# The order of the expert tiles in the last stage of a decoder-layer kernel: four computed tiles, sixty stored, sixty-four computed

## The chip, the cores and the metric

One core of one Trainium2 chip. The metric is the device time of one execution in microseconds (us), the median of three runs. Of the core's engines, TensorE (PE) multiplies matrices, VectorE (DVE) and ScalarE (ACT) work on elements, GpSimd (POOL) issues gathers here, and SyncE (SP) issues the other loads.

## The reference

A decoder layer on 512 tokens of width 1024: RWKV-7 time mixing and dilated attention side by side, an output projection, then a product-key expert layer over 16384 experts. Each token has 8 heads x 16 experts with gates; the part that the last stage computes is

```python
def eval_block(args):
    xc, ec, gc = args
    u = u_tab[ec]
    act = jax.nn.gelu(jnp.einsum('cd,chkd->chk', xc, u), approximate=False)
    return jnp.einsum('chk,chkd->cd', act * gc, v_tab[ec])
```

followed by the residual and a final RMS norm.

## The kernel before

The kernel has several stages; the last one (`experts`) does the expert layer in two ways at once. For 384 of the 512 tokens (three blocks of 128) every expert is computed densely, 128 experts (one *tile*) at a time over 128 tiles: first layer (`hidden`: u times the normed tokens, 24 matmuls of 384 columns), gelu, times a gate matrix that is zero where an expert wasn't chosen, second layer (`outputs`: 18 matmuls of 512 columns, summed in PSUM over all tiles). Operands are split in a high and a low part, so that each product takes three passes (lines 203 to 205). For the last 128 tokens the 128 chosen experts are gathered row by row: a *step* i gathers u rows and does a dot on VectorE (L2126), and 24 steps (LAG) later gathers v rows and combines them into the result (L2139). A gather brings 128 rows.

Sixty tiles have their first layer done ahead, 30 in the routing stage and 30 at the start of the last one, and stored in HBM; I call them *stored*. The other 68 are *fresh*: first and second layer in the last loop. That loop runs over n = 0 to 127, on every engine in the same order. Before the change n below 68 is fresh and the rest stored. Per tile:

- SP (L1952 to L1959): every fourth tile the gates of the next four; u four fresh tiles ahead; v three tiles ahead, waiting for v_lo of an earlier tile; the stored hidden tile two ahead, into three buffers.
- ScalarE (L2066 to L2085): for a fresh tile gelu and the high part of a later u; then v_hi (L2080), which waits until PE has done with the tile two earlier, and a_hi (L2082).
- VectorE (L2147 to L2176): for a fresh tile u_lo (L2108); the dots of the tile; the product of hidden and gates (L2165), for a stored tile after its load landed; v_lo (L2169); a_lo (L2172); the combines.
- PE (L2263 to L2271): for a fresh tile its first layer, then the second layer of the tile before. It waits for v_lo and a_lo. The last two tiles' second layers are interleaved by token block.

How many steps have gone before tile n is in `steps_before`: 8/5 a tile over the fresh ones, 3/4 over the stored ones. POOL issues the gathers, three u and three v buffers deep. `tile_of` says which expert tile stands at place n. Then the tokens' results are normed and stored.

Of the kernel before, what the change touches and what calls it, by code (L numbers as in the profile page):

```python
# [26 lines left out]
ACT = mybir.ActivationFunctionType  # L27
# [18 lines left out]
NKEY = 128  # L46
# [9 lines left out]
TD = GT * P  # L56
SW = 64
NSW = TD // SW
NSEL = PH * TOPK
NEARLY = 30  # L60
NMID = 30
NAHEAD = NEARLY + NMID
NLATE = NKEY - NAHEAD
# [1751 lines left out]
def experts(nc, S, dram):  # L1815


    sem = S.sem
    UR, SB = RQ, len(ROUTE_TILES)
    VR = 4  # L1820
    GR, GN = 2, 4
    HR = 3
    GB = 3
    LAG = TOPK + 8
# [5 lines left out]
    with ExitStack() as ctx:  # L1830
        def sb(name, shape, dt=F32):
            return ctx.enter_context(nc.sbuf_tensor(name, shape, dt))
# [9 lines left out]
        with ExitStack() as building:  # L1842
            def sg(name, shape):
# [10 lines left out]
        act_g = sb("hidden", [P, 2, TD])  # L1854
# [13 lines left out]
        s_uhi, s_ulo, s_h, s_gelu, s_gated, s_ahi, s_alo = (sem("e_uhi"), sem("e_ulo"), sem("e_h"), sem("e_gelu"),  # L1868
                                                            sem("e_gated"), sem("e_ahi"), sem("e_alo"))
# [12 lines left out]
        v_rows = dram["v"].rearrange("i j d -> (i j) d")  # L1882
        tab = S.tab
        NH = NMID + NLATE

        def tile_of(n):

            return NAHEAD + n if n < NLATE else n - NLATE

        def out_bank(t, d):  # L1890
            return 2 + 2 * t + d

        def steps_before(n):

            if n <= NLATE:
                return n * 8 // 5
            return min(NLATE * 8 // 5 + (n - NLATE) * 3 // 4, NSEL + LAG)

        def low_done(m):

# [11 lines left out]
        @block.sync  # L1912
        def _(sp):
            def load_u(m):
                if m >= UR and m < NH:
                    if m - UR >= 2:
                        sp.wait_ge(*low_done(m - UR))
                    sp.dma_start(u_raw[:, (SB + m) % UR, :], dram["u_t"][:, NEARLY + m, :]).then_inc(
                        s_u[(SB + m) % UR], 16)

            def load_v(n):
                if n >= VR:
                    sp.wait_ge(s_vlo, n - VR + 1)
                sp.dma_start(v_raw[:, n % VR, :], dram["v"][:, tile_of(n), :]).then_inc(s_v[n % VR], 16)  # L1924

            def load_gates(g):
                if g >= GR:
                    sp.wait_ge(s_gated, GN * (g - GR + 1))
                j = tile_of(GN * g)
                sp.dma_start(gates[:, g % GR, :, :, :], dram["gates_in"][:, :, j:j + GN, :]).then_inc(s_g[g % GR], 16)  # L1930

            def load_hidden(n):
                m = n - NLATE
                if m >= HR:
                    sp.wait_ge(s_gated, n - HR + 1)
                sp.dma_start(ahead[:, m % HR, :], dram["hidden"][m]).then_inc(s_back[m % HR], 16)

            for r in range(NSTEP):
                if r % 2 == 1:
                    load_u(r // 2 + UR)  # L1940
            sp.wait_ge(s_used, NSTEP)
            for m in range(NSTEP // 2 + UR, NMID + UR):
                load_u(m)
                if m == NMID:
                    for n in range(VR - 1):
                        load_v(n)
            for e in range(2):
                written(sp, e)
            load_gates(0)
            for k in range(HR):  # L1950
                sp.wait_ge(s_store[k], 16 * len(range(k, NMID, HR)))
            for n in range(NKEY):  # L1952
                if n % GN == 0 and n + GN < NKEY:
                    load_gates(n // GN + 1)
                load_u(NMID + UR + n)
                if n + VR - 1 < NKEY:
                    load_v(n + VR - 1)
                if NLATE <= n + 2 < NKEY:
                    load_hidden(n + 2)  # L1959
            for i, t in enumerate((GT, *range(GT))):  # L1960
                for d in range(2):
                    w = slice(d * T, (d + 1) * T)
                    sp.wait_ge(s_sc, 2 * i + d + 1)
                    sp.dma_start(dram["out"][t * P:(t + 1) * P, w], S.h[:, t, w]).then_inc(s_out, 16)
            sp.wait_ge(s_out, 32 * TT)
# [32 lines left out]
        def _(act):  # L1998
            def split_u(m):
                if m < NH:  # L2000
                    act.wait_ge(s_u[(SB + m) % UR], 16 * ((SB + m) // UR + 1))
                    act.wait_ge(s_h, m - 1)
                    act.activation(u_hi[:, m % 2, :], u_raw[:, (SB + m) % UR, :], ACT.Copy).then_inc(s_uhi, 1)
# [48 lines left out]
            for r in range(NSTEP):  # L2052
# [3 lines left out]
                if r % 2 == 1:  # L2056
                    m = r // 2 + 1
# [6 lines left out]
                store(m)  # L2064
            dots = 0
            for n in range(NKEY):  # L2066
                if n < NLATE:
                    act.wait_ge(s_h, NMID + n + 1)
                    if n == 0:
                        written(act, 0)  # L2070
                    if n >= 2:
                        act.wait_ge(s_alo, n - 1)
                    act.activation(act_g[:, n % 2, :], S.ps[:, (NMID + n) % 2, 0:TD], ACT.Gelu).then_inc(s_gelu, 1)  # L2073
                    split_u(NMID + n + 2)
                act.wait_ge(s_v[n % VR], 16 * (n // VR + 1))
                if n == 0:
                    written(act, 1)
                if n >= 2:
                    act.wait_ge(s_o, n - 1)
                act.activation(v_hi[:, n % 2, :], v_raw[:, n % VR, :], ACT.Copy).then_inc(s_vhi, 1)  # L2080
                act.wait_ge(s_gated, n + 1)
                act.activation(a_hi[:, n % 2, :], act_g[:, n % 2, :], ACT.Copy).then_inc(s_ahi, 1)  # L2082
                while dots < NSEL // BATCH and steps_before(n + 1) >= BATCH * (dots + 1) + 2:
                    selected(dots)
                    dots += 1  # L2085
# [15 lines left out]
        def _(dve):  # L2101
            v = nc.vector

            def split_u(m):
                if m < NH:
                    dve.wait_ge(s_uhi, m - 1)
                    dve.wait_ge(s_h, m - 1)
                    v.tensor_tensor(u_lo[:, m % 2, :], u_raw[:, (SB + m) % UR, :], u_hi[:, m % 2, :].bitcast(F32),  # L2108
                                    ALU.subtract).then_inc(s_ulo, 1)
# [36 lines left out]
            written(dve, 0)  # L2146
            for n in range(NKEY):  # L2147
                p = n % 2
                if n < NLATE:
                    split_u(NMID + n + 1)  # L2150
                some = range(steps_before(n), steps_before(n + 1))
                for i in some:
                    if i < NSEL:
                        dot(i)
                if n < NLATE:
                    dve.wait_ge(s_gelu, NMID + n + 1)
                    hidden = act_g[:, p, :]
                else:
                    m = n - NLATE
                    dve.wait_ge(s_alo, n - 1)  # L2160
                    dve.wait_ge(s_back[m % HR], 16 * (m // HR + 1))
                    hidden = ahead[:, m % HR, :]
                g = n // GN
                dve.wait_ge(s_g[g % GR], 16 * (g // GR + 1))
                v.tensor_tensor(act_g[:, p, :].rearrange("p (s t) -> p s t", t=SW),  # L2165
                                hidden.rearrange("p (s t) -> p s t", t=SW), gates[:, g % GR, :, n % GN, :],
                                ALU.mult).then_inc(s_gated, 1)
                dve.wait_ge(s_vhi, n + 1)
                v.tensor_tensor(v_lo[:, p, :], v_raw[:, n % VR, :], v_hi[:, p, :].bitcast(F32),  # L2169
                                ALU.subtract).then_inc(s_vlo, 1)  # L2170
                dve.wait_ge(s_ahi, n + 1)
                v.tensor_tensor(a_lo[:, p, :], act_g[:, p, :], a_hi[:, p, :].bitcast(F32),  # L2172
                                ALU.subtract).then_inc(s_alo, 1)
                for i in some:
                    if i >= LAG:
                        combine(i - LAG)  # L2176
# [36 lines left out]
        def _(pe):  # L2213
            def hidden(m):
                if m >= 2:
                    pe.wait_ge(*low_done(m))
                    pe.wait_ge(s_gelu, m - 1)
                for k in range(KT):
                    w = slice(k * P, (k + 1) * P)
                    last = three_pass(nc, S.ps[:, m % 2, 0:TD], u_hi[:, m % 2, w], u_lo[:, m % 2, w],  # L2220
                                      S.xn_hi[:, k, 0:TD], S.xn_lo[:, k, 0:TD], k == 0, k == KT - 1)
                last.then_inc(s_h, 1)
# [38 lines left out]
            for m in range(NSTEP // 2 + 1, NMID):  # L2261
                hidden(m)
            for n in range(NKEY):  # L2263
                if n < NLATE:
                    hidden(NMID + n)
                if 0 < n < NKEY - 1:
                    outputs(n - 1)
            outputs(NKEY - 2, range(0, GT - 1))
# [158 lines left out]
```

## Time and profile before

| | us |
|---|---|
| median of three runs | 1736.76 (1733.96 to 1739.7) |
| profiled execution, its own time | 1737.52 |
| its span, first to last instruction | 1735.4 |
| PE busy | 1672.4 (96%) |
| VectorE busy | 1330.6 (77%) |
| ScalarE / POOL busy | 700.9 (40%) / 610.7 (35%) |

Matmuls are pipelined, so a busy PE is not PE at its peak; the pace of the last stage is read from the starts of the instructions that wait for PE. The DMA share is the busy share of the core's 16 DMA engines.

### The profile page before, as it was taken

To read this page: it belongs to the slowest core of one execution; us is meant where nothing else is said; L and a number is where in the kernel's file an instruction comes from. 1 tells how busy PE (TensorE), PEld (TensorE's weight loads), DVE (VectorE), ACT (ScalarE), POOL (GpSimd) and SP (SyncE) were. 2 spreads that over 40 slices of the span, in tenths; PEclk is the share of its full clock that TensorE was granted. 3 is DMA by queue.
4 is the path that set the end of the run, shared out by engine and by line. 5 is a ranking of instruction groups with operands and counts; after the bars stand their busy time and mean duration, and the time that the engine had idled before them with its cause. 6 is when DMAs were issued, how large, how long until landed. Compare 5 with 4: busy or idle time off the path is not lost.

```text
span 1735.4 us, 29171 instructions
## 1 busy us (share of the span) xinstructions
PE 1672.4 (96%) x11401; PEld 1475.1 (85%) x11401; DVE 1330.6 (77%) x2732; ACT 700.9 (40%) x1080; POOL 610.7 (35%) x393
## 2 busy tenths in 40 slices
PE   9999989989899999999999999999999999999997
PEld 6877459968788888999999999999999998778886
DVE  5654755567399998999936668888888888888777
ACT  4111752224333334888853333333333333333334
POOL 0000110100256675333342236556565555443120
PEclk9999899999999999999999999999999999999999
DMA  6220010012223344455779788999999999999994
GB/s 237 87 96 25 1 50 4 4 55 105 79 97 116 116 150 156 164 215 204 269 270 343 242 288 323 366 348 349 349 351 359 355 335 323 396 371 365 326 313 177
DMA packets 128040, 380.88 MB, mean 219 GB/s; under 512 B 12064, under 2 KB 52384, under 8 KB 126880
## 3 DMA queue, kind: packets, MB, share of 16 engines
q1 hardware_dynamic: 81104, 207.28, 33.6%
q0 software_dynamic: 37728, 159.40, 24.8%
q10 hardware_dynamic: 9072, 12.35, 2.0%
q8 instruction: 90, 1.47, 0.3%
q14 instruction: 46, 0.38, 0.1%
HBM read 339.92 MB, written 39.06 MB: 218 GB/s over the span
## 4 chain that ended last, share of the span: by engine, by line
PE 46%; DVE 10%; DMA 2%; ACT 0%; issue 0%; POOL 0%; SPq 0%; DVEq 0%; ACTq 0%; POOLq 0%
PE ps L203 15%; PE ps L205 15%; PE ps L204 15%; DVE gated_cols L2116 5%; DVE wout_raw L2116 2%; DMA mixed<-hidden_ahead 2%; DVE wout_raw L2119 2%; PE ps L2234 1%; DVE v_lo L2169 0%; DVE h L2191 0%; ACT v_hi L2080 0%; DVE h L2198 0%; POOL u_lo L1976 0%; ACT u_selected L2041 0%; SPq L1924 0%
## 5 line engine op out<-in xcount | busy, mean ns | idle before, releaser
L203 PE MATMUL ps<-v_hi,a_hi 128*128 128x512 f32 x768 | 300.0, 391 | 4.6 <-DVE a_lo L2172 4.4
L204 PE MATMUL ps<-v_lo,a_hi 128*128 128x512 f32 x768 | 299.5, 390 | 0.0
L205 PE MATMUL ps<-v_hi,a_lo 128*128 128x512 f32 x768 | 299.5, 390 | 0.0
L1993 POOL DMA_INDIRECT v_selected<-in_v,expert_index x128 | 184.4, 1440 | 295.6 <-DVE h L2139 281.7
L203 PE MATMUL ps<-xn_hi,u_hi 128*128 128x384 f32 (+1 forms) x800 | 275.0, 344 | 10.6 <-DMA sub_keys<-in_keys_t 5.1
L204 PE MATMUL ps<-xn_lo,u_hi 128*128 128x384 f32 (+1 forms) x800 | 272.2, 340 | 0.0
L205 PE MATMUL ps<-xn_hi,u_lo 128*128 128x384 f32 (+1 forms) x800 | 272.1, 340 | 0.0
L2169 DVE TENSOR_TENSOR v_lo<-wout_raw,v_hi 128x1024 fp32r<-128x1024 f32 x128 | 156.7, 1224 | 100.6 <-ACT v_hi L2080 99.3
L1984 POOL DMA_INDIRECT u_selected<-in_u_rows,expert_index x128 | 180.2, 1407 | 138.7 <-DVE hidden_selected L2126 109.0
L2080 ACT ACTIVATE v_hi<-wout_raw 128x1024 fp32r<-128x1024 f32 x128 | 135.0, 1054 | 139.3 <-PE ps L205 139.3
L2073 ACT ACTIVATE hidden<-ps 128x384 f32<-128x384 f32 x68 | 33.4, 491 | 358.8 <-PE ps L205 358.8
L203 PEld LDWEIGHTS ps<-v_hi,a_hi 128*128 128x128 f32 x768 | 144.5, 188 | 35.0 <-DVE v_lo L2169 6.0
L205 PEld LDWEIGHTS ps<-v_hi,a_lo 128*128 128x128 f32 x768 | 144.6, 188 | 30.0
L1586 POOL TENSOR_TENSOR wq_lo<-wq_raw,wq_hi 128x1024 fp32r<-128x1024 f32 x44 | 113.0, 2569 | 157.8 <-ACT wq_hi L1633 157.8
L204 PEld LDWEIGHTS ps<-v_lo,a_hi 128*128 128x128 f32 x768 | 144.5, 188 | 27.3
L2139 DVE SCALAR_TENSOR_TENSOR h<-v_selected,act_selected,h 128x1024 f32<-128x1024 f32 x128 | 163.9, 1280 | 4.4 <-DMA v_selected<-in_v,expert_index 0.7
L203 PEld LDWEIGHTS ps<-xn_hi,u_hi 128*128 128x128 f32 x800 | 151.4, 189 | 15.0 <-DMA sub_keys<-in_keys_t 5.4
L2126 DVE CUSTOM_DVE_ANT_0 dot_products<-u_selected,xn_tok 128x1024 bf16<-128x1024 f32 x128 | 153.6, 1219 | 13.4 <-DMA u_selected<-in_u_rows,expert_index 13.3
L204 PEld LDWEIGHTS ps<-xn_lo,u_hi 128*128 128x128 f32 x800 | 151.4, 189 | 2.9
L205 PEld LDWEIGHTS ps<-xn_hi,u_lo 128*128 128x128 f32 x800 | 151.2, 189 | 0.6
L203 PE MATMUL ps<-xn_hi,wq_hi 128*128 128x384 f32 (+1 forms) x352 | 128.0, 364 | 6.6 <-POOL wq_lo L1586 6.5
L205 PE MATMUL ps<-xn_hi,wq_lo 128*128 128x384 f32 (+1 forms) x352 | 125.5, 356 | 0.0
(319 smaller groups left out, 3116.5 us busy)
## 6 DMA issues: line engine op xcount, KB each, us to landing
wq_raw<-in_u_t SPq DMA_DIRECT2D x128, 512.0 KB, 4.8
wout_raw<-in_v SPq DMA_DIRECT2D x128, 512.0 KB, 7.0
gate_matrix<-gate_stage POOLq DMA_DIRECT2D x6, 4096.0 KB, 14.3
gates<-gate_matrix SPq DMA_DIRECT2D x32, 768.0 KB, 8.2
win_raw<-in_win_t SPq DMA_DIRECT2D x25, 512.0 KB, 3.5
mixed<-hidden_ahead SPq DMA_DIRECT2D x60, 192.0 KB, 7.4
wq_raw<-in_wq_t SPq DMA_DIRECT2D x16, 512.0 KB, 3.9
hidden_ahead<-hidden_route ACTq DMA_DIRECT2D x30, 192.0 KB, 2.0
```

The source lines that it names most:

```text
L203: nc.tensor.matmul(out, w_hi, m_hi, start=first, stop=False)
L204: nc.tensor.matmul(out, w_hi, m_lo, start=False, stop=False)
L205: return nc.tensor.matmul(out, w_lo, m_hi, start=False, stop=last)
L1586: st.do(pool.tensor_tensor(w_lo[:, n % SPL, :], raw[:, n % RQ, :], w_hi[:, n % SPL, :].bitcast(F32), ALU.subtract), s_lo)
L1984: pool.indirect_dma_start(u_sel[:, i % GB, :], None, u_rows, bass.IndirectOffsetOnAxis(S.expert[:, i:i + 1], 0)).then_inc(s_usel[i % GB], 16)
L1993: pool.indirect_dma_start(v_sel[:, k % GB, :], None, v_rows, bass.IndirectOffsetOnAxis(S.expert[:, k:k + 1], 0)).then_inc(s_vsel[k % GB], 16)
L2080: act.activation(v_hi[:, n % 2, :], v_raw[:, n % VR, :], ACT.Copy).then_inc(s_vhi, 1)
L2116: v.tensor_scalar(cols[r % R][:, q, :], S.const("iota"), tab[:, 1, tok:tok + 1], tab[:, 2, tok:tok + 1], ALU.is_equal, ALU.mult).then_inc( ...
L2119: v.tensor_tensor(rows[r % R][:, :, :], bc(S.const("iota"), 1, Q), bc(tab[:, 0, r * Q:(r + 1) * Q], 2, NKEY), ALU.is_equal).then_inc(s_row ...
L2126: v.tensor_tensor_reduce(products[:, i % 2, :], u_sel[:, i % GB, :], S.xn_tok[:, :], 1.0, 0.0, ALU.mult, ALU.add, h_sel[:, i:i + 1]).then_ ...
L2139: v.scalar_tensor_tensor(S.h[:, GT, :], v_sel[:, k % GB, :], a_sel[:, k:k + 1], S.h[:, GT, :], ALU.mult, ALU.add).then_inc(s_sum, 1)
L2169: v.tensor_tensor(v_lo[:, p, :], v_raw[:, n % VR, :], v_hi[:, p, :].bitcast(F32), ALU.subtract).then_inc(s_vlo, 1)
```

## The change

Places 0 to 3 (LEAD = GN = 4) are fresh, 4 to 63 stored, 64 to 127 fresh. `fresh_before(n)` and `back_before(n)` count the tiles of either kind ahead of place n, and every index that was n or n - 68 goes over to them. The steps go with the kind of tile as before. (One blank line more at the function's head is left out of the diff.)

```diff
@@ -1882,19 +1883,30 @@
         v_rows = dram["v"].rearrange("i j d -> (i j) d")
         tab = S.tab
         NH = NMID + NLATE
+        LEAD = GN
+        NBACK = NKEY - NLATE
+
+        def is_back(n):
+
+            return LEAD <= n < LEAD + NBACK
+
+        def fresh_before(n):
+
+            return n if n < LEAD else max(LEAD, n - NBACK)
+
+        def back_before(n):
+            return n - fresh_before(n)
 
         def tile_of(n):
 
-            return NAHEAD + n if n < NLATE else n - NLATE
+            return back_before(n) if is_back(n) else NAHEAD + fresh_before(n)
 
         def out_bank(t, d):
             return 2 + 2 * t + d
 
         def steps_before(n):
 
-            if n <= NLATE:
-                return n * 8 // 5
-            return min(NLATE * 8 // 5 + (n - NLATE) * 3 // 4, NSEL + LAG)
+            return min(fresh_before(n) * 8 // 5 + back_before(n) * 3 // 4, NSEL + LAG)
 
         def low_done(m):
 
@@ -1930,7 +1942,7 @@
                 sp.dma_start(gates[:, g % GR, :, :, :], dram["gates_in"][:, :, j:j + GN, :]).then_inc(s_g[g % GR], 16)
 
             def load_hidden(n):
-                m = n - NLATE
+                m = back_before(n)
                 if m >= HR:
                     sp.wait_ge(s_gated, n - HR + 1)
                 sp.dma_start(ahead[:, m % HR, :], dram["hidden"][m]).then_inc(s_back[m % HR], 16)
@@ -1952,10 +1964,11 @@
             for n in range(NKEY):
                 if n % GN == 0 and n + GN < NKEY:
                     load_gates(n // GN + 1)
-                load_u(NMID + UR + n)
+                if not is_back(n):
+                    load_u(NMID + UR + fresh_before(n))
                 if n + VR - 1 < NKEY:
                     load_v(n + VR - 1)
-                if NLATE <= n + 2 < NKEY:
+                if is_back(n + 2):
                     load_hidden(n + 2)
             for i, t in enumerate((GT, *range(GT))):
                 for d in range(2):
@@ -2064,14 +2077,15 @@
                 store(m)
             dots = 0
             for n in range(NKEY):
-                if n < NLATE:
-                    act.wait_ge(s_h, NMID + n + 1)
+                if not is_back(n):
+                    f = fresh_before(n)
+                    act.wait_ge(s_h, NMID + f + 1)
                     if n == 0:
                         written(act, 0)
                     if n >= 2:
                         act.wait_ge(s_alo, n - 1)
-                    act.activation(act_g[:, n % 2, :], S.ps[:, (NMID + n) % 2, 0:TD], ACT.Gelu).then_inc(s_gelu, 1)
-                    split_u(NMID + n + 2)
+                    act.activation(act_g[:, n % 2, :], S.ps[:, (NMID + f) % 2, 0:TD], ACT.Gelu).then_inc(s_gelu, 1)
+                    split_u(NMID + f + 2)
                 act.wait_ge(s_v[n % VR], 16 * (n // VR + 1))
                 if n == 0:
                     written(act, 1)
@@ -2146,17 +2160,18 @@
             written(dve, 0)
             for n in range(NKEY):
                 p = n % 2
-                if n < NLATE:
-                    split_u(NMID + n + 1)
+                f = fresh_before(n)
+                if not is_back(n):
+                    split_u(NMID + f + 1)
                 some = range(steps_before(n), steps_before(n + 1))
                 for i in some:
                     if i < NSEL:
                         dot(i)
-                if n < NLATE:
-                    dve.wait_ge(s_gelu, NMID + n + 1)
+                if not is_back(n):
+                    dve.wait_ge(s_gelu, NMID + f + 1)
                     hidden = act_g[:, p, :]
                 else:
-                    m = n - NLATE
+                    m = back_before(n)
                     dve.wait_ge(s_alo, n - 1)
                     dve.wait_ge(s_back[m % HR], 16 * (m // HR + 1))
                     hidden = ahead[:, m % HR, :]
@@ -2261,8 +2276,8 @@
             for m in range(NSTEP // 2 + 1, NMID):
                 hidden(m)
             for n in range(NKEY):
-                if n < NLATE:
-                    hidden(NMID + n)
+                if not is_back(n):
+                    hidden(NMID + fresh_before(n))
                 if 0 < n < NKEY - 1:
                     outputs(n - 1)
             outputs(NKEY - 2, range(0, GT - 1))
```

VectorE (DVE) from the end of place 5 to the a_lo of place 6, before: a fresh tile, with u_lo, two dots and no combine.

```order
L2108 TENSOR_TENSOR u_lo<-wq_raw,u_hi 128x1024
L2126 ISA dot_products,hidden_selected<-u_selected,xn_tok 128x1024
L2126 ISA hidden_selected 128x1
L2126 ISA dot_products,hidden_selected<-u_selected,xn_tok 128x1024
L2126 ISA hidden_selected 128x1
L2165 TENSOR_TENSOR hidden<-hidden,gates 128x384
L2169 TENSOR_TENSOR v_lo<-wout_raw,v_hi 128x1024
L2172 TENSOR_TENSOR a_lo<-hidden,a_hi 128x384
```

After, at the same place: a stored tile (its product reads mixed, the buffer of the stored tiles), with one dot.

```order
L2140 ISA dot_products,hidden_selected<-u_selected,xn_tok 128x1024
L2140 ISA hidden_selected 128x1
L2180 TENSOR_TENSOR hidden<-mixed,gates 128x384
L2184 TENSOR_TENSOR v_lo<-wout_raw,v_hi 128x1024
L2187 TENSOR_TENSOR a_lo<-hidden,a_hi 128x384
```

The u_lo and one dot have gone from this place to a later one; no combine stands at it in either order.

VectorE from the end of place 29 to the a_lo of place 30, before: a fresh tile with combines (h<-v_selected) and a dot.

```order
L2139 SCALAR_TENSOR_TENSOR h<-v_selected,act_selected,h 128x1024 x2
L2108 TENSOR_TENSOR u_lo<-wq_raw,u_hi 128x1024
L2126 ISA dot_products,hidden_selected<-u_selected,xn_tok 128x1024
L2126 ISA hidden_selected 128x1
L2165 TENSOR_TENSOR hidden<-hidden,gates 128x384
L2169 TENSOR_TENSOR v_lo<-wout_raw,v_hi 128x1024
L2172 TENSOR_TENSOR a_lo<-hidden,a_hi 128x384
```

After, at the same place: a stored tile with a combine and a dot (and once in sixteen steps the product of act_selected and its gates).

```order
L2148 TENSOR_TENSOR act_selected<-act_selected,gate_tok 128x16
L2153 SCALAR_TENSOR_TENSOR h<-v_selected,act_selected,h 128x1024
L2140 ISA dot_products,hidden_selected<-u_selected,xn_tok 128x1024
L2140 ISA hidden_selected 128x1
L2180 TENSOR_TENSOR hidden<-mixed,gates 128x384
L2184 TENSOR_TENSOR v_lo<-wout_raw,v_hi 128x1024
L2187 TENSOR_TENSOR a_lo<-hidden,a_hi 128x384
```

A combine and a dot now stand at a stored tile here; before, they stood together at stored tiles from place 68 on.

PE near its end, 40 matmuls before the last, before: second layers alone.

```order
L203 MATMUL ps<-v_hi,a_hi 128x512
L204 MATMUL ps<-v_lo,a_hi 128x512
L205 MATMUL ps<-v_hi,a_lo 128x512
L203 MATMUL ps<-v_hi,a_hi 128x512
L204 MATMUL ps<-v_lo,a_hi 128x512
```

After, at the same place: the last tile's first layer (u_hi, u_lo) ends there.

```order
L203 MATMUL ps<-xn_hi,u_hi 128x384
L204 MATMUL ps<-xn_lo,u_hi 128x384
L205 MATMUL ps<-xn_hi,u_lo 128x384
L203 MATMUL ps<-v_hi,a_hi 128x512
L204 MATMUL ps<-v_lo,a_hi 128x512
```

The first layer of the last tile now stands ahead of the closing second layers.

## Rows read from the trace of the kernel before

**Rows 1.** page, part 1: engine, busy us, share of the span, instructions
```profile
PE 1672.4 (96%) x11401; PEld 1475.1 (85%) x11401; DVE 1330.6 (77%) x2732; ACT 700.9 (40%) x1080; POOL 610.7 (35%) x393
```

**Rows 2.** windows: stretch and length, busy us (instructions) of each engine, PEclk, DMA share, GB/s
```profile
935.00:1030.00 95.00, 95.00 (x480) 86.77 (x480) 60.14 (x84) 32.77 (x48) 25.95 (x22) 1.00 0.79 266
1030.00:1466.00 436.00, 436.00 (x2209) 399.58 (x2208) 371.33 (x465) 146.54 (x213) 255.09 (x166) 1.00 0.94 346
1470.00:1588.00 118.00, 113.79 (x490) 92.17 (x489) 104.79 (x144) 42.12 (x56) 49.24 (x38) 0.99 1.02 384
1588.00:1718.00 130.00, 130.00 (x576) 107.66 (x575) 98.19 (x122) 46.67 (x65) 22.69 (x22) 1.00 0.87 299
```

**Rows 3.** timeline of ScalarE: start us, duration us, engine, line, operation [idle before, releaser]
```profile
1457.43 0.49 ACT L2073 ACTIVATE hidden<-ps 128x384 f32<-128x384 f32 x1 [5.51 <-PE ps L205]
...
1465.73 0.49 ACT L2073 ACTIVATE hidden<-ps 128x384 f32<-128x384 f32 x1 [6.46 <-PE ps L205]
1466.12 1.05 ACT L2080 ACTIVATE v_hi<-wout_raw 128x1024 fp32r<-128x1024 f32 x1
...
1469.87 1.06 ACT L2080 ACTIVATE v_hi<-wout_raw 128x1024 fp32r<-128x1024 f32 x1 [2.29 <-PE ps L205]
...
1503.42 1.06 ACT L2080 ACTIVATE v_hi<-wout_raw 128x1024 fp32r<-128x1024 f32 x1 [1.43 <-PE ps L205]
...
1523.78 1.06 ACT L2080 ACTIVATE v_hi<-wout_raw 128x1024 fp32r<-128x1024 f32 x1 [2.85 <-PE ps L205]
...
1587.46 1.06 ACT L2080 ACTIVATE v_hi<-wout_raw 128x1024 fp32r<-128x1024 f32 x1 [2.00 <-PE ps L205]
...
1591.54 1.06 ACT L2080 ACTIVATE v_hi<-wout_raw 128x1024 fp32r<-128x1024 f32 x1 [2.61 <-PE ps L205]
...
1718.02 1.06 ACT L2080 ACTIVATE v_hi<-wout_raw 128x1024 fp32r<-128x1024 f32 x1 [2.61 <-PE ps L205]
```

**Rows 4.** waits, 1470 to 1588 us: who waited for whom, total us, times, longest
```profile
DVE hidden L2165 <- issue: 6.3, 5, 2.7
...
PE ps L203 <- DVE a_lo L2172: 4.1, 3, 2.1
```

**Rows 5.** timeline of SP around tile 76
```profile
1502.86 0.43 SPq L1936 DMA_DIRECT2D mixed<-hidden_ahead  x1
```

**Rows 6.** timeline of VectorE, the product of tile 78
```profile
1515.40 0.56 DVE L2165 TENSOR_TENSOR hidden<-mixed,gates 128x384 f32<-128x384 f32 x1 [2.75 <-issue]
```

**Rows 7.** timeline of PE at three places of the last stage
```profile
1465.53 0.39 PE L203 MATMUL ps<-v_hi,a_hi 128*128 128x512 f32 x1
...
1520.37 0.63 PE L205 MATMUL ps<-v_hi,a_lo 128*128 128x512 f32 x1
...
1717.76 0.39 PE L203 MATMUL ps<-v_hi,a_hi 128*128 128x512 f32 x1
...
1720.95 0.47 PE L203 MATMUL ps<-v_hi,a_hi 128*128 128x512 f32 x1 [0.31 <-DVE a_lo L2172]
```

**Rows 8.** DMA, 1470 to 1588 us: busy tenths, totals, issues with KB and median landing
```profile
DMA  9999999999999999999999999999999999999998
...
DMA packets 18846, 45.36 MB, mean 384 GB/s; under 512 B 1598, under 2 KB 10430, under 8 KB 18838
...
wout_raw<-in_v SPq DMA_DIRECT2D x27, 512.0 KB, 8.0
mixed<-hidden_ahead SPq DMA_DIRECT2D x27, 192.0 KB, 9.4
gates<-gate_matrix SPq DMA_DIRECT2D x6, 768.0 KB, 8.3
...
u_selected<-in_u_rows,expert_index POOLq DMA_INDIRECT x17, 8.0
```

**Rows 9.** page, part 5: busy us, mean ns of one, idle time before and its releaser
```profile
L2139 DVE SCALAR_TENSOR_TENSOR h<-v_selected,act_selected,h 128x1024 f32<-128x1024 f32 x128 | 163.9, 1280 | 4.4 <-DMA v_selected<-in_v,expert_index 0.7
...
L2126 DVE CUSTOM_DVE_ANT_0 dot_products<-u_selected,xn_tok 128x1024 bf16<-128x1024 f32 x128 | 153.6, 1219 | 13.4 <-DMA u_selected<-in_u_rows,expert_index 13.3
```

## Prediction

> **What bounds the kernel now.** I read the page first: TensorE (PE) is busy for 96% of the span [rows 1]. So a change of order can gain only where PE waits, and lose only where it makes PE wait. The last stage runs from about 904 us to the end, 831 of 1735 us, and I split it with the view of windows by what runs in it [rows 2]. Four stretches differ. While tiles with their first layer (fresh tiles) run beside u gathers alone (935 to 1030), PE is 100% busy and the DMA engines 0.79. Fresh tiles beside u and v gathers (1030 to 1466): PE 100%, DMA 0.94. Stored tiles beside both gathers (1470 to 1588): PE 113.79 of 118 us, the DMA share at 1.02 with 384 GB/s. Stored tiles beside v gathers alone (1588 to 1718): PE 100% again, DMA 0.87. Only the third loses anything; I call it the crowded stretch.
>
> The pace of the tiles is read from ScalarE, whose v_hi of tile n starts when PE has finished the second layer of tile n-2 [rows 3]. A fresh tile takes 8.30 us (gelu at 1457.43 and 1465.73), a stored tile with nothing in its way 4.08 us (v_hi of tiles 95 and 96 at 1587.46 and 1591.54). Tiles 68 to 94 are the crowded ones: v_hi of tile 68 starts at 1469.87, that of tile 95 at 1587.46, so 117.59 us for 27 tiles, against 27 x 4.08 = 110.16. The loss is 7.4 us. The last 32 intervals take 1718.02 - 1587.46 = 130.56 = 32 x 4.08: no loss.
>
> How it is lost: VectorE stood idle 6.3 us in all before the product of the hidden tile and its gates (L2165), in five waits, and PE 4.1 us before matmuls on a_lo [rows 4]. One wait followed to its end: behind the gates of four tiles and a v tile, SP issues the hidden tile for tile 78 at 1502.86 [rows 5]; VectorE starts its product only at 1515.40, after 2.75 us idle [rows 6], 12.5 us after the issue. PE then ran for a while at the lower of its two clock levels: a matmul of 512 columns is recorded with 0.63 us in place of 0.39 [rows 7].
>
> **The change part by part.** It removes and adds no arithmetic, no DMA and no byte: 68 fresh and 60 stored tiles, 128 dots and 128 combines stay. What moves is which gathers run beside the stored tiles. The rate of the gathers goes with the kind of tile, 8/5 of a step for a fresh and 3/4 for a stored one, and v gathers trail u gathers by 24 steps.
>
> *Before.* Steps 0 to 108 beside fresh tiles, 108 to 128 (u and v) beside stored tiles 68 to 94, the rest (v alone) beside 33 stored tiles.
>
> *After.* Four fresh tiles bring steps 0 to 6. Stored tiles 4 to 27 (24) bring steps 6 to 24: u alone. Stored tiles 28 to 63 (36) bring steps 24 to 51: u and v. Fresh tiles 64 to 111 bring both, the last 16 v alone. So the crowded stretch grows from 27 tiles to 36, and 33 tiles with v alone become 24 with u alone.
>
> *Fresh tiles, 68 as before:* change 0. They ran without loss beside one gather and beside both [rows 2]; a fresh tile has 8.30 us for its transfers, and what covers them is its first layer, 4.2 us of PE work that needs no v. If that cover were gone it would be a stored tile, priced next.
>
> *Crowded stored tiles.* A stored tile moves 512 KB of v, 192 KB of hidden and a quarter of 768 KB of gates [rows 8], 0.918 MB; a gathered block of 128 rows of 1024 floats is 0.524 MB. Before: 27 x 0.918 + 40 x 0.524 = 45.7 MB (the window shows 45.36 MB moved [rows 8]), over 117.59 us a rate of 389 GB/s with the DMA engines full. After: 36 x 0.918 + 54 x 0.524 = 61.3 MB, at 389 GB/s 157.7 us, against 36 x 4.08 = 146.9 of PE: a loss of 10.8. Counted by the gate loads instead (one in four tiles, 7 before and 9 after, with 7.4 us over 7) the loss is 9.6; by tiles 9.9. The added loss is between 2.2 and 3.4; I take 3.0, since the stretch is full in every slice and bytes count more than stalls.
>
> Here the Trainium skill would speak otherwise: its page DMA: Bandwidth & Descriptors, section Specifications, puts the ceiling of the fabric at 435 GB/s. By that, as an estimate, 1.70 MB for a crowded tile take 3.92 us, under 4.08, and neither kernel would lose anything to bandwidth; the trace shows 384 GB/s at a share of 1.02, and the measurement decides.
>
> *Stored tiles with u gathers alone (24).* No row shows this pair. The nearest is stored tiles with v alone: the same bytes (0.75 x 0.524 + 0.918 = 1.31 MB a tile, 321 GB/s at 4.08 us), loss 0. VectorE has a dot of 1.22 us where a combine of 1.28 stood [rows 9], so no more to do than there. The other bound is the crowded rate, 7.4 / 27 = 0.275 us a tile, 6.6 us for 24. Below nothing it can't be: these tiles replace tiles that lost nothing. I take 0, the nearer row.
>
> *Entry and return.* SP issues the first hidden tiles two tiles early, at tiles 2 and 3, behind u and v loads; before it did the same at tiles 66 and 67, and tile 68 lost nothing. On return, u tiles for four fresh tiles have lain in their buffers since the first four, both split halves of the next two stand ready, and PE's first layer of tile 64 waits for nobody. SP's next u load is free to go at once. I count 0 us; a late u tile would cost at most one landing, about 8 us.
>
> *The end.* The last tile becomes a fresh one. ScalarE does its gelu before the last v_hi, so v_hi starts 0.59 us after PE's next matmul (1466.12 against 1465.53) where it was 0.26 (1718.02 against 1717.76), and the closing chain of ScalarE and VectorE hangs on it [rows 3, 7]. PE's stall there, 0.47 us now (1720.95, where 1717.76 + 12 x 4.08 / 18 = 1720.48 was due), grows by the same. +0.3 us.
>
> Sum: 1737.5 (the profiled run's own time) + 3.0 + 0.3 = 1740.8. That run lies 0.8 above the median of 1736.8, so against the median 1740.1.
>
> **Rivals.** (a) *The u-only stretch stalls as well.* A dot stands ahead of the product on VectorE, where the combine stands behind it, so a late u gather holds the tile itself. Priced at the crowded rate: + 6.6, 1746.7; it decides from the point where a gather lands more than three steps (three buffers; 3 x 4.08 / 0.75 = 16 us) after its issue. For it: VectorE waited 13.3 us for u gathers somewhere in the kernel [rows 9]. Against: the view of waits lists none of them in the crowded stretch, beside the waits shown [rows 4], and gathers land in 8 us even there [rows 8].
> (b) *Stalls beget stalls.* By fours the crowded tiles lost 0.55, 0.34, 4.03, 0, 1.92, 0.33 and 0.20 us (eight v_hi starts from 1469.87 to 1591.54, less 16.33 each, the worst from 1503.42 to 1523.78 [rows 3]). If all nine groups of the new stretch go like the three in the middle (2.0 each), the loss is 17.9: 1747.5. For it: VectorE is nearly full there (104.79 of 118 us), a late hidden tile delays the next load, and the half clock comes on top. Against: after each stall the next groups recovered.
> (c) *The stalls are accidents of landing, not bytes.* Five of the seven groups lost 0.28 on the mean; nine such lose 2.6, which is 4.8 less than now: 1732.3. The ceiling of 435 GB/s in the Trainium skill's page is on this side. For it: the new stretch begins from relaxed queues, since the 24 tiles before it ask 321 GB/s, where the old one began at a share of 0.94. Against: all 40 slices of that window stand at 8 or 9 tenths or more [rows 8].
>
> **How the numbers follow.** Forecast 0.50; (a) 0.15; (b) 0.17; (c) 0.18. A measurement of this kernel tells about 0.3%, 5.2 us, from no change: 1731.5 to 1742.0. The forecast lies inside; (a) and (b) are slower, 0.32; (c) straddles the lower edge, 0.08 faster and 0.10 inside. So faster 0.08, same 0.60, slower 0.32. The likeliest case's own range is 1737 to 1744; the range to hold 8 in 10 takes in the body of (c) and all but the ends of (a) and (b): 1732 to 1749.
>
> **What would show it.** v_hi of stored tiles 4 to 27 should stand 4.08 us apart, those of 28 to 63 take 156 to 158 us for 36 tiles with the DMA share at 1.0 or above, fresh tiles from 64 stay at 8.30, and the closing part be 0.3 us longer from PE's last first layer. Waits of the product (L2165 before) within the first 24 stored tiles would prove (a); a loss under 4 us in tiles 28 to 63 would prove (c). A fresh tile over 8.4 us after tile 64, or a PE wait for u_lo, would make the whole sum wrong.

## The result and the profile after

Twenty runs each: before 1737.63 us, after 1741.88 us in the median; ratio 1.0023, 95% interval 1.0014 to 1.0032, so about 4 us slower. The profiled run after took 1741.73 us; its span is 1739.9 us against 1735.4, 4.5 us more, and the parts of that can be read one by one.

Windows of the kernel after (columns as in [rows 2]): stored tiles beside u gathers, stored tiles beside u and v gathers, fresh tiles.

```profile
940.00:1036.00 96.00, 96.00 (x425) 79.48 (x424) 71.27 (x107) 33.96 (x47) 23.31 (x21) 1.00 0.94 324
1036.00:1194.00 158.00, 149.23 (x647) 120.13 (x646) 137.68 (x189) 55.77 (x74) 68.26 (x53) 1.00 1.02 385
1210.00:1720.00 510.00, 510.00 (x2581) 467.11 (x2580) 412.42 (x499) 171.16 (x248) 260.66 (x168) 1.00 0.87 317
```

The crowded stretch is now 158 us long instead of 118, PE is idle in 8.8 us of it instead of 4.2, and the DMA rate is what it was, 385 against 384 GB/s [rows 2]. The DMA share in this view adds up the times of the packets over the time of 16 engines, so it can pass 1. The u-only stretch and the fresh tiles lose nothing.

ScalarE's timeline, starts of v_hi at tiles 4, 5, 6, 28, 32, 36, 40 and 44.

```profile
937.66 1.06 ACT L2094 ACTIVATE v_hi<-wout_raw 128x1024 fp32r<-128x1024 f32 x1 [1.34 <-PE ps L205]
...
942.20 1.06 ACT L2094 ACTIVATE v_hi<-wout_raw 128x1024 fp32r<-128x1024 f32 x1 [3.07 <-PE ps L205]
...
946.28 1.06 ACT L2094 ACTIVATE v_hi<-wout_raw 128x1024 fp32r<-128x1024 f32 x1 [2.61 <-PE ps L205]
...
1036.04 1.06 ACT L2094 ACTIVATE v_hi<-wout_raw 128x1024 fp32r<-128x1024 f32 x1 [2.61 <-PE ps L205]
...
1052.36 1.06 ACT L2094 ACTIVATE v_hi<-wout_raw 128x1024 fp32r<-128x1024 f32 x1 [1.45 <-PE ps L205]
...
1070.96 1.06 ACT L2094 ACTIVATE v_hi<-wout_raw 128x1024 fp32r<-128x1024 f32 x1 [1.23 <-PE ps L205]
...
1087.59 1.06 ACT L2094 ACTIVATE v_hi<-wout_raw 128x1024 fp32r<-128x1024 f32 x1 [1.60 <-PE ps L205]
...
1106.85 1.06 ACT L2094 ACTIVATE v_hi<-wout_raw 128x1024 fp32r<-128x1024 f32 x1 [1.24 <-PE ps L205]
```

From tile 6 to 28 it is 89.76 us for 22 tiles, 4.08 each: no loss. So is the step from 5 to 6; the one into tile 5 took 4.54, the price of the entry. From there groups of four should take 16.33; they take 16.32, 18.60, 16.63, 19.26. The loss comes in every second group.

Waits in the crowded stretch (who waited for whom, total us, times, longest).

```profile
DVE hidden L2180 <- issue: 11.9, 6, 3.2
...
PE ps L203 <- DVE a_lo L2187: 8.4, 6, 2.6
```

The product of hidden tile and gates waited 11.9 us in place of 6.3, PE 8.4 in place of 4.1 [rows 4]. The word `issue` says that the profile shows no event that ended the wait; by the kernel the product waits there for its hidden tile. The trace of before has the landing of the one issued at 1502.86 [rows 5], 12.5 us after its issue, which is when the product of tile 78 began:

```profile
DMA to landing us min/median/max: 12.5/12.5/12.5
```

One of the waits after, on SP and on VectorE, for tile 34:

```profile
1050.37 0.37 SPq L1942 DMA_DIRECT2D gates<-gate_matrix  x1
1051.51 0.33 SPq L1936 DMA_DIRECT2D wout_raw<-in_v  x1
1051.89 0.43 SPq L1948 DMA_DIRECT2D mixed<-hidden_ahead  x1
```
```profile
1064.20 0.56 DVE L2180 TENSOR_TENSOR hidden<-mixed,gates 128x384 f32<-128x384 f32 x1 [2.55 <-issue]
```

The hidden tile is issued 1.5 us behind the gates, at 1051.89, and used at 1064.20, 12.3 us later: the same picture as at tile 78 before [rows 5, 6].

PE at the end: the first second-layer matmul behind the last first layer, and the one that waits for a_lo.

```profile
1721.99 0.39 PE L203 MATMUL ps<-v_hi,a_hi 128*128 128x512 f32 x1
...
1725.50 0.47 PE L203 MATMUL ps<-v_hi,a_hi 128*128 128x512 f32 x1 [0.63 <-DVE a_lo L2187]
```

Twelve matmuls from 1721.99 are due to end at 1724.71; the next starts at 1725.50. That stall is 0.79 us, where it was 0.47 [rows 7].

I measure the loss of a stretch from the starts of PE's first second-layer matmul of each tile, less 4.08 us a tile (and 4.22 where a first layer stands between). The crowded stretch lost 7.4 us before and 11.7 after, +4.3; the end +0.3. Together that is the 4.5 of the span within 0.1; the loop also began 0.6 us earlier, and its head with the entry cost 0.5 more, which cancel.

The 7.4 us of before hold a part that the stretch after has not. Behind the wait for tile 78, PE ran for 3.4 us at a granted clock of 0.50, the lower of its two levels (1.2 GHz):

```profile
1518.80:1522.20 3.40, 3.40 (x10) 2.62 (x9) 3.40 (x6) 0.53 (x1) 2.87 (x2) 0.50 0.95 354
```

The step from tile 78 to 79 lost 1.7 us. In the crowded stretch after, the granted clock is 1.00 (2.4 GHz) throughout, though PE waited up to 2.6 us there, and the step behind such a wait (tile 34 to 35) lost 0.3. So some 1.4 us of the 7.4 are clock, and the waits alone cost about 6.0 before and 11.7 after.

### The profile page after: what moved, and what is told of

Read it like the earlier page. It is cut to its first block, busy times and chain, and to the rows that moved or that the text cites. A ratio compares the mean times of both kernels' runs of the same rounds, so it can differ in the third digit from the quotient of the medians.

```text
span 1739.9 us, 29171 instructions
## 1 busy us (share of the span) xinstructions
PE 1671.2 (96%) x11401; PEld 1472.8 (85%) x11401; DVE 1322.9 (76%) x2732; ACT 701.4 (40%) x1080; POOL 618.5 (36%) x393
## 4 chain that ended last, share of the span: by engine, by line
PE 42%; DVE 13%; DMA 4%; issue 1%; ACT 0%; POOL 0%; SPq 0%; DVEq 0%; ACTq 0%; POOLq 0%
PE ps L203 14%; PE ps L205 14%; PE ps L204 14%; DVE gated_cols L2130 5%; DMA mixed<-hidden_ahead 4%; DVE wout_raw L2130 3%; DVE wout_raw L2133 2%; DVE v_lo L2184 1%; DVE h L2153 1%; DVE dot_products L2140 0%; PE ps L2249 0%; DVE h L2206 0%; DVE hidden L2180 0%; ACT v_hi L2094 0%; DVE a_lo L2187 0%
## 5 line engine op out<-in xcount | busy, mean ns | idle before, releaser
L2006 POOL DMA_INDIRECT v_selected<-in_v,expert_index x128 | 197.1, 1540 | 277.8 <-DVE h L2153 264.4
L1997 POOL DMA_INDIRECT u_selected<-in_u_rows,expert_index x128 | 174.8, 1365 | 152.8 <-DVE hidden_selected L2140 125.2
```

The source lines that it names most:

```text
L1997: pool.indirect_dma_start(u_sel[:, i % GB, :], None, u_rows, bass.IndirectOffsetOnAxis(S.expert[:, i:i + 1], 0)).then_inc(s_usel[i % GB], 16)
L2006: pool.indirect_dma_start(v_sel[:, k % GB, :], None, v_rows, bass.IndirectOffsetOnAxis(S.expert[:, k:k + 1], 0)).then_inc(s_vsel[k % GB], 16)
```

## Experiments

Theory B is that of the prediction: the crowded tiles ask for more bytes than the DMA engines move. Rival Q: the hidden tile is asked for too late and behind too much in SP's queue. All ratios are to the kernel before, run beside; its median there was 1737.7 to 1739.5.

**e1, half the bytes of the v gathers.**

```diff
+v_half = dram["v"].rearrange("i j (a d) -> (i j a) d", a=2)
...
-pool.indirect_dma_start(v_sel[:, k % GB, :], None, v_rows,
+wide = D if k < GB else D // 2
+pool.indirect_dma_start(v_sel[:, k % GB, 0:wide], None, v_rows if k < GB else v_half,
...
```

> The changed kernel, in which each v gather from the fourth on brings 512 floats of a row in place of 1024 (the rows of the last 128 tokens come out of other values; what is left out is half of the v gathers' bytes). Waits, instructions and the load queue of SP stay. Theory B (bytes): the crowded stored tiles 28 to 63 lose time because they ask for more bytes than the DMA engines move. They ask 61.3 - 27 x 0.262 = 54.3 MB, at 385 to 389 GB/s 140 to 141 us, under the 147 us of PE: loss in that stretch 0 to 2 us in place of 11.7, about 1731 us in all, the DMA share there under 1. Rival Q (queue): the hidden tile is late because it stands behind gates and a v tile in SP's queue and is asked for only two tiles ahead; gathers come from another queue, so the loss stays at 8 to 12 us and the time at about 1741.

Measured 1729.8 us, ratio 0.9946 (0.993 to 0.9963). Window of tiles 28 to 63:

```profile
1036.00:1190.00 154.00, 154.00 (x685) 127.74 (x684) 143.15 (x196) 58.52 (x77) 74.81 (x55) 1.00 1.01 369
```

The loss of the stretch is 0.3 us with the queue of SP untouched, as B says; Q alone falls. But the share stands at 1.01, not under 1: B's own sign was wrong, and with a full share at 369 GB/s PE was busy for the whole window.

**e2, hidden tiles three ahead in four buffers.**

```diff
-HR = 3
+HR = 4
...
-if is_back(n + 2):
-    load_hidden(n + 2)
+if is_back(n + 3):
+    load_hidden(n + 3)
```

> The changed kernel with four buffers for stored hidden tiles in place of three, each asked for three tiles ahead in place of two; the same bytes. Theory B: a full queue is not shortened by asking earlier; only the one more buffered tile (0.2 MB, 0.5 us) is won: loss of tiles 28 to 63 10 to 12 us, 1741 us. Rival Q: the waits of the product were up to 3.2 us long, and a tile more of lead is 4.1 us, so they vanish: loss 0 to 2, about 1731 us.

Measured 1734.6 us, ratio 0.9972 (0.9956 to 0.9988). Window, waits and DMA of tiles 28 to 63:

```profile
1036.00:1190.00 154.00, 152.78 (x667) 123.55 (x666) 141.05 (x192) 56.90 (x74) 73.04 (x54) 1.00 1.04 397
```
```profile
ACT v_hi L2094 <- DMA wout_raw<-in_v: 24.0, 11, 3.2
...
DVE hidden L2180 <- issue: 8.4, 12, 1.1
```
```profile
GB/s 408 381 401 405 397 384 403 398 405 391 392 401 402 400 386 394 404 407 399 379 401 405 396 387 391 405 403 399 380 398 406 402 388 391 403 408 393 383 404 407
DMA packets 24953, 61.15 MB, mean 397 GB/s; under 512 B 2128, under 2 KB 13406, under 8 KB 24945
```

The loss there is 4.0 us in place of 11.7, between the two forecasts. The waits for hidden tiles are now many and small (12, at most 1.1 us), but another load is late instead: ScalarE waited 24.0 us for v tiles, 11 times and up to 3.2 us, and never for one in this stretch of the change. So part of what B expected, a debt that shows at another load, is there too. Nearly the same bytes move at 397 GB/s. Compare the slices with those of the change:

```profile
DMA  9999999999999999999999999999999999999999
GB/s 404 384 400 402 360 402 403 402 311 355 403 407 392 393 394 395 401 306 325 417 401 406 382 395 402 407 323 362 397 410 402 389 391 397 406 337 342 390 414 383
DMA packets 24921, 60.80 MB, mean 385 GB/s; under 512 B 2137, under 2 KB 13492, under 8 KB 24913
```

There, slices of 306 to 362 GB/s stand between those of 400, most of them in pairs, though busy tenths are 9 throughout; with the deeper load none is under 379. One pair, behind the wait for tile 34, as windows and as packets of the change:

```profile
1067.60:1071.50 3.90, 3.84 (x18) 2.87 (x17) 3.90 (x6) 1.06 (x2) 2.99 (x2) 1.00 0.94 311
1071.50:1075.50 4.00, 4.00 (x19) 3.34 (x18) 4.00 (x7) 1.21 (x3) 1.05 (x2) 1.00 1.02 354
```
```profile
DMA packets 439, 1.21 MB, mean 311 GB/s; under 512 B 52, under 2 KB 195, under 8 KB 439
...
DMA packets 930, 1.42 MB, mean 354 GB/s; under 512 B 30, under 2 KB 770, under 8 KB 930
```

In the first the share falls to 0.94: the engines are not full, so too little is asked for. In the second it is full at 354 GB/s, and 770 of 930 packets are under 2 KB: there the short rows of the gates crowd together. The deeper load moves as many short rows without such a slice. So the 389 GB/s on which the sum rested was not the most that the engines can move, but what they moved when asked in this way. Whether the 4.0 us that remain are bytes over what they can move, or v tiles asked for too late in their turn, no run here tells.

**e3, the gates behind the hidden tile in SP's queue** (the two lines of `load_gates` moved behind `load_hidden`).

> The changed kernel with the gates of the next four tiles issued behind the hidden tile of the same place in SP's queue, in place of ahead of the v tile; the same bytes. Theory B: the debt is the same, it only shows at another tile: loss of tiles 28 to 63 10 to 13 us, about 1741 us. Rival Q: 768 KB less stand before the hidden tile, about 2 us of transfer, so more than half of the loss goes: 3 to 6 us, about 1735 us.

Measured 1736.01 us, ratio 0.9984 (0.9974 to 0.9995).

```profile
1036.00:1190.00 154.00, 152.07 (x657) 121.25 (x656) 140.40 (x192) 55.60 (x72) 72.73 (x54) 1.00 1.04 396
```
```profile
DVE hidden L2180 <- issue: 11.8, 15, 1.1
```

Loss 6.3 us, just over half of 11.7, again spread over many small waits: at the edge of what Q expected, and far from B. The rate is 396 GB/s with the old three buffers, so it was not their number alone that held it at 385, but the order of the requests too.

**e4, 36 fresh tiles first** (`LEAD = 36`), so that all 60 stored tiles are crowded.

> The changed kernel with 36 fresh tiles first, then the 60 stored ones, then 32 fresh: all 60 stored tiles have u and v gathers beside them. Theory B: 60 x 0.918 + 90 x 0.524 = 102.2 MB, at 389 GB/s 262.9 us against 244.9 of PE: loss 18 us, 20 at the 0.33 us a tile of the changed kernel; 1748 to 1751 us. Rival A (accidents of landing, a few whatever the length, as at the head of a stretch): loss 8 to 13, 1739 to 1743 us.

Measured 1754.8 us, ratio 1.0093 (1.0076 to 1.011).

```profile
1215.00:1460.00 245.00, 231.16 (x997) 185.15 (x996) 214.89 (x293) 85.53 (x113) 110.53 (x83) 1.00 1.02 384
```

The loss is 21 us over 60 tiles, 0.35 a tile against 0.33 in the change, more than B's 18 to 20, and the time lies 4 us above B's range. The loss goes with the number of crowded tiles; accidents are out.

If crowding is what costs, gathers can be paced instead of tiles moved. **e5** paces them in the order of before, **e6** in that of the change:

```diff
-return min(fresh_before(n) * 8 // 5 + back_before(n) * 3 // 4, NSEL + LAG)
...
+at, done = [0], 0.0
+for n in range(NKEY):
+    one = done < LAG or done >= NSEL
+    if is_back(n):
+        done += 0.75 if one else 0.5
+    else:
+        done += 2.25 if one else 1.6
+    at.append(min(int(done + 1e-6), NSEL + LAG))
...
```

That is e5, with `LEAD = NLATE` beside it; e6 has 1.0 in place of 0.75.

> The order of before (68 fresh, then 60 stored), the gathers paced by what they ask: half a step a stored tile while u and v gathers both run, 3/4 as before with v alone; 2.25 steps a fresh tile while u runs alone, 8/5 with both. No byte less. A stored tile beside both asks 0.918 + 0.524 = 1.44 MB, 353 GB/s; the half v gathers moved 369 GB/s without loss. Theory B+L (bytes, and loads asked for too late to keep the DMA engines fed): loss 0 to 1 us in place of 7.6, a ratio of 0.995 to 0.997 to before. Rival G (the gate loads stall whatever the pace): 4 to 7 us stay, 0.998 to 1.000.

Measured 1730.79 us, ratio 0.9955 (0.9938 to 0.9971).

```profile
1470.00:1570.00 100.00, 99.19 (x437) 81.56 (x436) 81.65 (x113) 36.77 (x50) 24.53 (x23) 1.00 0.97 351
```

> The order of the change, paced in the same way: a whole step a stored tile while u runs alone (1.44 MB), half a step with both, 2.25 steps a fresh tile while one runs alone, 8/5 with both. Theory B+L: loss 0 to 1 in place of 12.4, and the end 0.3 us longer than before: ratio 0.995 to 0.998 to before, level with the other order paced alike, so that the order by itself is worth nothing but the 0.3 us. Rival G: the stalls stay at half or more, and with 60 in place of 40 loaded tiles this order stays 2 to 5 us behind the other.

Measured 1735.01 us, ratio 0.9977 (0.9961 to 0.9993).

```profile
1036.00:1190.00 154.00, 154.00 (x681) 127.51 (x680) 126.33 (x172) 55.68 (x77) 38.44 (x38) 1.00 0.97 353
```

In both the loss of the crowded stretch is gone at 351 to 353 GB/s but for 1.3 us at tile 70 of e5; that part of rival G falls. That the two orders would be level came out wrong: e6 is 4.2 us behind e5, as far as rival G had it, though not in the crowded stretch. In its profiled run the entry cost 2.9 us, beside waits of VectorE for u gathers:

```profile
DVE dot_products L2154 <- DMA u_selected<-in_u_rows,expert_index: 4.5, 3, 2.2
```

That run, the slowest of the twelve, had also lost over 7 us more before the last loop, in code that is the same, so its span says nothing on the order, and whether the other runs lose as much at the entry is not shown.

**e7, the order and pace of before with both of e2 and e3.**

> The order and pace of before, with four hidden buffers, three tiles ahead, and the gates behind the hidden tile. Theory B+L: 45.7 MB at the 397 GB/s that the deeper load reached are 115.2 us against 110.2, less the 3 to 4 us that full buffers absorb at the head: loss 1 to 2 in place of 7.6, ratio 0.996 to 0.998. A pure bytes theory at 389 GB/s keeps 7 us: 1.000.

Measured 1732.01 us, ratio 0.997 (0.9952 to 0.9988).

```profile
1470.00:1588.00 118.00, 117.33 (x509) 94.62 (x508) 108.43 (x147) 44.39 (x58) 50.53 (x39) 1.00 1.04 395
```

Loss of the crowded stretch 2.9 us in place of 7.4, at 395 GB/s: a little over the forecast, far from the 7 of bytes at 389.

**e8, paced, deep and with the gates behind, order of before.**

> The order of before, paced, with the deeper hidden load and the gates behind: everything at once. Theory B+L: nothing is left to win over the paced order alone, loss 0 to 0.5, ratio 0.995 to 0.997. If it is faster than the paced order by over 2 us, a wait that this account has not named was left there.

Measured 1731.0 us, ratio 0.996 (0.9947 to 0.9974): level with e5. The crowded stretch lost nothing, but the head of the loop 3.0 us. There PE waited 3.4 us for the first v_lo, to 916.80, and from 916.0 its clock was granted at 0.50 (1.2 GHz) for 6.8 us:

```profile
916.00:922.80 6.80, 6.00 (x14) 4.78 (x15) 6.00 (x10) 2.44 (x4) 1.95 (x2) 0.50 0.94 326
```

**e9 and e10, paced and deep, gates where they were,** in the order of before and of the change.

> The order of before, paced by what the gathers ask, hidden tiles three ahead in four buffers, the gates where they were. Bytes and late loads are both answered: no loss at tiles 68 on (the paced order alone lost 1.3 there), 0.5 to 1 at the head of the loop; the fastest of all, ratio 0.994 to 0.997 to before.

Measured 1728.84 us, ratio 0.9945 (0.993 to 0.996): the fastest, 9 us under before.

```profile
1470.00:1570.00 100.00, 100.00 (x443) 82.81 (x442) 82.90 (x114) 36.55 (x50) 24.68 (x23) 1.00 0.98 355
1580.00:1710.00 130.00, 130.00 (x576) 107.63 (x575) 96.88 (x120) 46.89 (x65) 20.22 (x20) 1.00 0.84 291
```

> The order of the change under the same two measures. If the order matters only by how long u and v gathers run together beside stored tiles, it is now level with the other order but for the 0.3 us at the end and up to 3 us at the head, where the first stored tiles follow the start of the loop at once: ratio 0.995 to 0.999. If the order costs something else of its own, it stays over 4 us behind the other.

Measured 1731.88 us, ratio 0.9966 (0.9954 to 0.9979).

```profile
1036.00:1180.00 144.00, 144.00 (x637) 119.25 (x636) 118.02 (x162) 51.65 (x71) 35.41 (x35) 1.00 0.98 353
```

Neither loses in its stored tiles beyond the entry. 3.0 us stay between the orders: 0.3 at the end, and in the profiled runs 1.7 at the head of the loop (3.3 us lost in the first four tiles against 1.6, where 0.5 to 1 had been forecast for e9). Of the 1.7, 1.2 stand beside a longer time at the lower clock, 6.8 us in e10 against 3.4 in e9, and 0.5 is the entry, as in the change:

```profile
915.10:918.50 3.40, 3.20 (x8) 2.56 (x9) 2.81 (x5) 1.32 (x2) 0.76 (x1) 0.50 1.00 350
...
914.60:921.40 6.80, 5.80 (x14) 4.57 (x15) 6.80 (x11) 2.65 (x4) 2.99 (x2) 0.50 1.03 411
```

All five kernels with four buffers lose 1.6 to 2.9 us in this way at the start of the loop, with a wait of PE for the first v_lo of 2.6 to 3.4 us; those with three lose 0.1 there. Why that wait comes with the fourth buffer was not tried. The last us between e9 and e10 is within what runs of one kernel differ, and whether the head loses more in this order every time was not tried either.

## Why the prediction was right, and where not

- *The whole:* +3.3 us were forecast, +4.0 measured by the ratio; 1740.1 against 1741.88, inside the likeliest case's own range. No change clear of noise was given 0.60, and the ratio lies inside the 0.3%; with twenty runs each it is told from no change all the same (1.0014 to 1.0032).
- *Crowded stored tiles grow from 27 to 36:* right, and e4 adds a third point. The term was mis-sized: +3.0 forecast, +4.3 measured (11.7 where 10.4 was taken; 158.6 us for the 36 tiles, just over the 156 to 158 that should show it). That it came so near is in part luck: about 1.4 of the 7.4 us that were scaled up were the lower clock behind one wait, which did not come again. The waits alone went from about 6.0 to 11.7, +5.7, where 6.0 scaled by tiles would have given +2.0.
- *Its reason:* half right. The sum took the 389 GB/s of before as a ceiling, "since the stretch is full in every slice and bytes count more than stalls". e2 moved nearly the same bytes at 397 and took 7.7 of the 11.7 us away: two thirds of the loss go when the hidden tile is asked for earlier. e3 took 5.4 away, at 396. What the last third is, 4.0 us in e2, is open: ScalarE then waits for v tiles. Late loads cost only where the bytes are many: with fewer of them at a time, e1, e5 and e6 lose 0 to 1.3 us in that stretch with the old three buffers. Both kernels ask in the same way, with the same buffers, lead and order of the queue, and the rate came out equal, 384 and 385 GB/s. So the sum held for another reason than the one it gave.
- *u gathers alone:* right, 0. Rival (a) is out: behind the entry every one of these tiles takes 4.08.
- *Fresh tiles, return:* right, 0. *Entry:* 0.5 us into tile 5 that was counted as 0.
- *The end:* right, 0.32.
- *Rivals (b), (c):* (c) is out by e1 and e4. (b) named the late load that delays the next one, and that is there: behind the wait for tile 34 the next hidden tile is issued 7.05 us after the one before, at 1066.30. But that one was in time, and every second group loses 2 to 3 us, not each 2.0. The half clock that (b) counted on top did not come in this stretch.
- *The ceiling of 435 GB/s* (the Trainium skill, DMA: Bandwidth & Descriptors, Specifications) was weighed and set aside. The most that a crowded stretch of these runs shows is 397 GB/s over 154 us, in e2; the best slice of the change has 417. The same table of the Trainium skill gives about 358 GB/s as the limit of HBM for one core. The crowded windows of the change (385) and of e2 (397) pass it, with this program on one core.

## What to carry to other kernels

When work is moved past other work, count the tiles that will stand beside both heavy streams; the loss goes with their number (7.4, 11.7 and 21 us for 27, 36 and 60 tiles). A DMA share at 1.0 does not say that bytes are the limit: before trusting a rate as a ceiling, ask one buffer earlier for the load that is waited for, and look which load is waited for then. And pacing a background stream by what runs beside it can be worth more than the order of the tiles (here 8 us, in e5, against 4). When a loss is scaled up to a longer stretch, take out first what the lower clock added to it.

## What the runs showed of the hardware

The mean busy share of the DMA engines was 1.01 at 369 GB/s, 1.02 at 385 and 1.04 at 397. The last two are nearly the same transfers, asked for earlier; in the first half of each v row was left out, and PE was busy throughout. So a share of 1 told neither how much was left nor whether a load was late.

The lower clock (0.50 granted, 1.2 GHz) came with some waits of PE and not with others: with 2.1 us before the second layer of tile 78 (the kernel before, for 3.4 us) and with 2.6 to 3.4 us at the start of the loop (five runs, for 3.4 or 6.8 us), but not with up to 2.6 us in the crowded stretch of the change.
